# The second block woven by tile: gating first, then the dilated attention from the last tile, with each tile's norms and projection beside the next tile's heads

## What was changed

The weight items of `w_in` are taken in the order gate v, u, q, k, v. The layer norm of the gate's v, the spatial matmuls and the gating products move from the attention's steps into the projections. The gating norms of all four tiles move ahead of the attention too. The attention runs from tile 3 down to tile 0, and its loop has 28 steps in place of 19: at fixed steps behind a tile's last unit follow its attention norm, its output projection, the norm of that, the addition, and the feed-forward norm. The four items of `w_out` are held through the loop. The scaled and masked scores and their maximum are formed by one instruction per head (with the opposite sign, which the exponential's scale of -1 undoes) in place of two and a `tensor_reduce` per unit. In every RMS norm of the kernel, the inverse root is formed by ScalarE alone as exp(-0.5 ln(mean + eps)), in place of VectorE, ScalarE's square root and VectorE's reciprocal. Some buffers and gain rows get other places.

```diff
+        BACKWARD = list(reversed(range(TILES)))
+        units2 = [(tile, c) for tile in BACKWARD for c in range(4)]
+
+        NORMED, TURNED, PROJECTED, COPIED, ADDED, SCALED, HALVED = (
+            [4 * r + s for r in range(TILES)] for s in (7, 8, 9, 10, 11, 12, 15))
+        STEPS2 = HALVED[-1] + 1
...
-            token_major(("qk", 0), xt, 2, by_tile_ready(pre_norm), lambda tile: ("qk_made", 0, tile))
-            token_major(("qk", 1), xt, 2, by_tile_ready(pre_norm), lambda tile: ("qk_made", 1, tile))
-            token_major(("v2",), xt, 2, by_tile_ready(pre_norm), lambda tile: ("v2_made", tile))
+            def token_major_all(job, made):
+                token_major(job, xt, 2, by_tile_ready(pre_norm), lambda tile: (made, *job[1:], tile))
+
+            token_major_all(("v_gate",), "v_gate_made")
...
+            for g in range(8):
+                bank = claim("all", ("spatial", g), ("gated", g))
...
+            mark("banks_filled", "gates_mixed")
+            token_major_all(("qk", 1), "qk_made")
+            token_major_all(("v2",), "v2_made")
+            mark("banks_filled", "projected")
+            turn_norm(gate_norm, BACKWARD[0])
+            turn_norm(gate_norm, BACKWARD[1])
...
+            turn_norm(gate_norm, BACKWARD[2])
+            turn_norm(gate_norm, BACKWARD[3])
...
-            for s in range(len(units2) + 3):
...
+            held = [take() for _ in range(4)]
+            y2_banks = [None, None]
+
+            def project_gating(tile):
+                for half in range(2):
+                    n, w = held[2 * half + 1]
+                    wait_item(n)
+                    y2_banks[half] = claim("fill", ("y2", half, tile), ("y2_made", tile, half))
+                    pe.wait_ge(*at(*gate_norm.done(tile)))
+                    for c in range(4):
+                        done = mm3(y2_banks[half], [of_tile(h, 4 + c, tile) for h in xt],
+                                   [h[:, c * 512:(c + 1) * 512] for h in w], c == 0, False)
+                    if tile == BACKWARD[-1]:
+                        done.then_inc(*up("items_used", "item_used", n))
+
+            def project_attention(tile):
+                for half in range(2):
+                    n, w = held[2 * half]
+                    wait_item(n)
+                    pe.wait_ge(*at(*attn_norm.done(tile)))
+                    for c in range(4):
+                        done = mm3(y2_banks[half], [of_tile(h, c, tile) for h in xt],
+                                   [h[:, c * 512:(c + 1) * 512] for h in w], False, c == 3)
+                    done.then_inc(*up("banks_filled", "y2", half, tile))
+                    if tile == BACKWARD[-1]:
+                        mark("banks_filled", "item_used", n)
+
+            for s in range(STEPS2):
                 if s < len(units2):
                     scores2(s)
+                if 0 <= s - 3 < len(units2):
+                    values2(s - 3)
                 if 0 <= s - 2 < len(units2):
                     turn_probabilities2(s - 2)
-                if s >= 3:
-                    values2(s - 3)
-                if 9 <= s < 13:
-                    mix(2 * (s - 9))
-                    mix(2 * (s - 9) + 1)
...
-            mark("banks_filled", "all_turned")
...
-            token_major(("y2", 0), xt, 2, lambda c, tile: attn_norm.done(tile), lambda tile: ("y2_made", tile, 0))
...
-            def turn_post(step):
...
-            token_major_by_tile(("y2", 1), xt, 2, lambda c, tile: attn_norm.done(tile), lambda tile: ("y2_made", tile, 1),
-                                turns(6, TILES, 2), turn_post)
+                for r, tile in enumerate(BACKWARD):
+                    if s == HALVED[r]:
+                        turn_norm(ff_norm, tile, "fill")
+                    if s == PROJECTED[r]:
+                        project_attention(tile)
+                    if s == TURNED[r]:
+                        turn_norm(attn_norm, tile, "fill")
+                        project_gating(tile)
...
-                             accum_out=stats[:, tile:tile + 1]).then_inc(*up("norm_squares", "squares", norm.tag, tile))
-
-            def norm_root(norm, tile):
-                act.wait_ge(*at("variance", norm.tag, tile))
-                A.activation(stats[:, 4 + tile:5 + tile], stats[:, 4 + tile:5 + tile], ACT.Sqrt).then_inc(
...
+            def norm_inverse(norm, tile):
+
+                act.wait_ge(*at("squares", norm.tag, tile))
+                act.wait_ge(*at("epsilon_set"))
+                A.activation(norm.stats("logarithm", tile), norm.stats("squares", tile), ACT.Ln, scale=1.0 / norm.width,
+                             bias=epsilon[:, EPS.index(norm.eps):EPS.index(norm.eps) + 1]).then_inc(*up("norm_inverses"))
+                act.wait_ge(*now("norm_inverses"))
+                A.activation(norm.stats("inverse", tile), norm.stats("logarithm", tile), ACT.Exp, scale=-0.5).then_inc(
+                    *up("norm_inverses", "inverse", norm.tag, tile))
...
+            A.dma_start(ln_rows[:, :], ln_rows_src).then_inc(*up("ln_rows_in", "ln_rows_in", by=16))
+            A.dma_start(w_sp[:, :, :], t["w_spatial"]).then_inc(*up("spatial_in", "spatial_in", by=16))
...
+            for tile in range(TILES):
+                A.activation(v_gate[:, tile, :], filled("v_gate", tile), ACT.Gelu,
+                             accum_out=v_mean[:, tile:tile + 1]).then_inc(*up("v_gate_made", "v_gate_made", tile))
...
+            for tile in range(TILES):
+                A.activation(u_gate[:, tile, :], filled("u_gate", tile), ACT.Gelu).then_inc(
+                    *up("u_made", "u_made", tile))
+            act.wait_ge(*at("v_squares"))
+            A.activation(stats[:, 4:8], stats[:, 0:4], ACT.Ln, scale=1.0 / W2,
+                         bias=epsilon[:, EPS.index(LN_EPS):EPS.index(LN_EPS) + 1]).then_inc(*up("norm_inverses"))
+            act.wait_ge(*now("norm_inverses"))
+            A.activation(stats[:, 8:12], stats[:, 4:8], ACT.Exp, scale=-0.5).then_inc(*up("norm_inverses", "v_inverse"))
...
+            norm_scale(gate_norm, BACKWARD[0])
+            norm_scale(gate_norm, BACKWARD[1])
...
+            norm_high(gate_norm, BACKWARD[0])
+            norm_scale(gate_norm, BACKWARD[2])
+            norm_high(gate_norm, BACKWARD[1])
+            norm_scale(gate_norm, BACKWARD[3])
...
+            norm_high(gate_norm, BACKWARD[2])
+            norm_high(gate_norm, BACKWARD[3])
+            act.wait_ge(*at("gates_mixed"))
+            A.dma_start(g_pm[:, :], g_pm_src).then_inc(*up("g_pm_in", "g_pm_in", by=16))
+            split_next()
...
-            for s in range(len(units2) + 3):
+            for s in range(STEPS2):
...
-                if s == 4:
-                    act.wait_ge(*at("v_variance"))
-                    A.activation(stats[:, 4:8], stats[:, 4:8], ACT.Sqrt).then_inc(*up("v_root", "v_root"))
...
-                    if k == 1:
...
+                for r, tile in enumerate(BACKWARD):
+                    if s == HALVED[r]:
+                        norm_high(ff_norm, tile)
+                    if s == SCALED[r]:
+                        norm_scale(ff_norm, tile)
+                    if s == COPIED[r]:
+                        for half in range(2):
+                            bank = filled("y2", half, tile)
+                            if r >= 2:
+                                act.wait_ge(*at("mixed2", BACKWARD[r - 2]))
+                            A.activation(y2[r % 2][:, half * 512:(half + 1) * 512], bank, ACT.Copy).then_inc(
+                                *up("y2_made", "y2_made", tile, half))
                         norm_square(post_norm, tile)
-                    if k == 1:
-                        norm_root(post_norm, tile)
-                    if k == 3:
-                        norm_scale(ff_norm, tile)
-                    if k == 5:
-                        norm_high(ff_norm, tile)
-
-            post = turns(6, TILES, 2)
-            for tile in range(TILES):
-                A.activation(y2[:, tile, 512:1024], filled("y2", 1, tile), ACT.Copy).then_inc(
-                    *up("y2_made", "y2_made", tile, 1))
-                post_step(post[2 * tile])
-                post_step(post[2 * tile + 1])
...
+                        norm_inverse(post_norm, tile)
+                    if s == TURNED[r]:
+                        norm_high(attn_norm, tile)
+                    if s == NORMED[r]:
+                        norm_scale(attn_norm, tile)
+            for _ in range(3):
+                split_next()
...
@@ -1918,8 +1944,42 @@
...
+            split_next()
+            split_next()
+            dve.wait_ge(*at("v_gate_made", TILES - 1))
+            V.tensor_scalar(v_mean, v_mean, -1.0 / W2, None, ALU.mult).then_inc(*up("centred"))
+            for n in range(TILES):
+                v = v_gate[:, n, :]
...
+            mark("centred", "v_squares")
+            split_next()
+            split_next()
+            for n in range(TILES):
+                v = v_gate[:, n, :]
...
```

(212 more changed lines are left out.)

142 lines of the change are left out of this document (32 added, 110 removed).

## The program it belongs to

```python
h = rms_norm(x, pre_mix_norm)
q, k, v_a, u, v_s = split(h @ w_in)               # five parts of width 512
q, k = partial_rotary(q), partial_rotary(k)       # 8 heads of 64
attn = dilated_mixture_attention(q, k, v_a)       # causal, every query tile sees all earlier key tiles
u = gelu(u); v = layer_norm(gelu(v_s))            # over 512
mixed_v = einsum('gij,bnjgc->bnigc', tril(w_spatial), v) + b_spatial   # 8 groups, chunks of 128 tokens
sgu = u * mixed_v
mixed = concatenate([rms_norm(attn), rms_norm(sgu)])
x = x + rms_norm(mixed @ w_out)
h = rms_norm(x, pre_ffn_norm)
x = x + rms_norm((silu(h @ w_gate) * (h @ w_up)) @ w_down)
```

## Where the time went without the edit

| what | before |
| --- | --- |
| median of 3 runs | 2395.78 us (2391.69 to 2396.37) |
| profiled execution: own time, span | 2393.23 us, 2391.5 us |
| TensorE matmul busy | 2240.9 us (94%) |
| VectorE busy | 1516.1 us (63%) |
| ScalarE busy | 987.5 us (41%) |
| GpSimd busy | 603.6 us (25%) |
| granted TensorE clock, mean | 0.965 |

### Profiler output for the unedited kernel

How to read it: one execution, slowest core, us unless ns; L and a number is a source line. 1 busy time by engine, 2 the same in 40 slices (tenths; PEclk the granted TensorE clock), 3 DMA queues, 4 the chain that set the end, 5 groups by cost and what they waited for, 6 DMA issues and landing times.

```text
span 2391.5 us, 27206 instructions
## 1 busy us (share of the span) xinstructions
PE 2240.9 (94%) x11009; PEld 1924.9 (80%) x11009; DVE 1516.1 (63%) x2307; ACT 987.5 (41%) x1434; POOL 603.6 (25%) x337
## 2 busy tenths in 40 slices
PE   6999998999899999989999999999899777999998
PEld 5756887889899999978888888888678556888887
DVE  3575345799998988847767777887842844332233
ACT  3453333333348998833333333323333434222322
POOL 1000002335453444414524434443210012000000
PEclk9999999999899999989999999999999768999999
DMA  3102233226357989987888888999422102222222
GB/s 148 54 18 70 94 123 115 71 89 211 115 176 281 345 337 356 344 291 286 318 300 307 318 295 330 367 355 357 177 80 88 36 12 76 97 97 96 99 96 81
DMA packets 127549, 448.63 MB, mean 188 GB/s; under 512 B 9408, under 2 KB 58688, under 8 KB 98752
## 3 DMA queue, kind: packets, MB, share of 16 engines
q1 hardware_dynamic: 31536, 225.46, 26.5%
q0 software_dynamic: 36864, 134.23, 15.4%
q10 hardware_dynamic: 59024, 87.20, 10.2%
HBM read 403.86 MB, written 42.99 MB: 187 GB/s over the span
## 4 chain that ended last, share of the span: by engine, by line
PE 62%; DVE 22%; ACT 8%; DMA 4%; issue 3%; ACTq 0%; POOL 0%; DVEq 0%
PE bank L432 19%; PE bank L433 19%; PE bank L434 19%; ACT hot_w L1163 2%; ACT staged L1178 2%; DMA row_xt_high<-in_u_experts,row_i 2%; ACT high L924 2%; DVE low L1436 2%; DVE hot L1785 1%; DVE resid L1700 1%; DMA raw<-in_v_experts 1%; DVE top_i L1648 1%; DVE key_score L1650 1%; PE bank L584 1%; DVE top_i L1654 1%
## 5 line engine op out<-in xcount | busy, mean ns | idle before, releaser
L1436 DVE TENSOR_TENSOR low<-raw,high 128x2048 fp32r<-128x2048 f32 x183 | 419.6, 2297 | 539.5 <-ACT high L924 538.2
L432 PE MATMUL bank<-xt_high,high 128*128 128x384 f32 (+1 forms) x1736 | 640.2, 369 | 28.4 <-ACT hidden L1118 11.6
L433 PE MATMUL bank<-xt_low,high 128*128 128x384 f32 (+1 forms) x1736 | 626.0, 361 | 0.0
L434 PE MATMUL bank<-xt_high,low 128*128 128x384 f32 (+1 forms) x1736 | 625.8, 361 | 0.0
L924 ACT ACTIVATE high<-raw 128x2048 fp32r<-128x2048 f32 x211 | 402.6, 1912 | 282.6 <-DMA raw<-in_weights 145.8
L432 PEld LDWEIGHTS bank<-xt_high,high 128*128 128x128 f32 x1736 | 331.0, 191 | 70.2 <-issue 37.6
L434 PEld LDWEIGHTS bank<-xt_high,low 128*128 128x128 f32 x1736 | 330.2, 190 | 28.5
L433 PEld LDWEIGHTS bank<-xt_low,high 128*128 128x128 f32 x1736 | 331.2, 191 | 26.9 <-issue 0.2
L432 PE MATMUL bank<-high,weight_high 128*128 128x512 f32 x768 | 299.1, 389 | 1.2 <-DVE weight_low L1826 1.1
L433 PE MATMUL bank<-low,weight_high 128*128 128x512 f32 x768 | 299.0, 389 | 0.0
L434 PE MATMUL bank<-high,weight_low 128*128 128x512 f32 x768 | 299.0, 389 | 0.0
(11 more groups left out here) (256 smaller groups left out, 3205.6 us busy)
## 6 DMA issues: line engine op xcount, KB each, us to landing
raw<-in_weights SPq DMA_DIRECT2D x83, 1024.0 KB, 4.8
raw<-in_u_tiles SPq DMA_DIRECT2D x64, 1024.0 KB, 6.6
raw<-in_v_experts SPq DMA_DIRECT2D x64, 1024.0 KB, 7.5
expert_gates<-staged ACTq DMA_DIRECT2D x12, 2048.0 KB, 10.5
gate_in<-expert_gates ACTq DMA_DIRECT2D x32, 768.0 KB, 11.4
spilled_hidden<-hidden ACTq DMA_DIRECT2D x20, 768.0 KB, 7.8
hidden<-spilled_hidden ACTq DMA_DIRECT2D x20, 768.0 KB, 9.2
resid<-in_x SPq DMA_DIRECT2D x4, 512.0 KB, 6.4
```

The costliest lines, as they stand in the source:

```text
L432: T.matmul(o, l[0], r[0], start=first, stop=False)
L433: T.matmul(o, l[0], r[1], start=False, stop=False)
L434: return T.matmul(o, l[1], r[0], start=False, stop=last)
L1436: V.tensor_tensor(low_items[n % RING][:, :], raw_items[n % RING][:, :], high_items[n % RING][:, :].bitcast(F32), ALU.subtract).then_inc(*u ...
```

## Timing with the edit

New time over old: 1.0168, so slower.

The changed kernel takes 2431.87 us (median of 6 runs, 2427.73 to 2446.17) against 2396.07 us for the kernel before on the same chips. The ratio is 1.0168, with a 95% interval of 1.0146 to 1.019. It was forecast at 2364 us, faster; it is slower by 36 us.

The account below looks back on a forecast made before the run. Where the change acts, chains rather than any single engine were to bound the kernel. 81 + 19 + 28 + 2 + 7 = 137 us against 167, 30 us less, and some 2 us from norms elsewhere gave 2364 us (2343 to 2385).

Parts of the forecast that it names:

- the price of the inverse: Inverse root in all norms: the forecast included no cost for table loads of its logarithms and exponentials.
- the shorter norm chains outside the rewoven stretch: Norms elsewhere in the kernel: their shorter chains were to give back some 2 us.
- its rival: Some 35 norms: each logarithm and exponential reloads ScalarE's table, two loads of 1.3 us, 2425 us; chance of slower 0.05.
- The second term: End of the projections to the feed-forward's first matmul, woven with attention: 137 us against 167, 30 us less.
- The gap ahead of the loop: Before the attention loop: tile 3 needs all keys turned and ScalarE copies them late, a new gap of 7 us.
- The heads with three tiles of projection beside them: Woven attention: matmuls 44 us, projection 32 us, turns 5 us, so 81 us; 19 us more for waits and clock.
- The last tile's tail: Behind the loop, covered by nothing: attention norm, 5 us of projection, squares, addition, norm, turn, low parts; 28 us.
- the first items of the feed-forward: Feed-forward's start: its first items are split behind the last norm, 2 us.
- the norms behind the attention: Stretch behind the attention, from 1936.6 us: norms fill about 21 us with TensorE busy only 8.95 of 20 us.
- VectorE's maxima: In the attention: the change takes 13.1 us of maxima out of it.

## Afterwards

### Why the prediction was wrong

**The main cause of the measured 36 us more: the norms' new inverse root reloads ScalarE's table twice per tile.** Every norm of the kernel forms exp(-0.5 ln(mean + eps)), and the trace has a load of 1.28 us ahead of each of the 36 logarithms and another ahead of each of the 36 exponentials, 92.4 us in all. With Identity in the logarithm's place, everything else as in the change, 4 of these 72 loads were left and the kernel took 2375.2 us in place of 2431.9. With the new inverse alone on the old order it took 2450.5 us in place of 2393.9. So the loads cost 57 us in the new order, and the whole new inverse 57 us in the old one. That is less than the 92 us that they fill, since part of them lay where ScalarE would have waited or where the other engines did not wait for it.

**Where they cost.** More than half lies outside the part that was rewoven. Up to the second block's first projection product it is 1764.2 us in the change against 1737.3 us without the logarithm's table: 27 us, of which the norms between the two blocks are the bulk: eight norms follow one another there, their stretch takes 49 us in place of 30, and ScalarE was busy 37.2 of the 49 us. From there to the feed-forward's first product it is 288.6 against 262.8 us: 26 us. From there to the end it is 4 us, four last norms with both loads in the chain.

**The step that failed: the price of the inverse.** The prediction counted 2 us of gain for the shorter norm chains outside the rewoven stretch and put the table loads of the logarithms and exponentials at nothing; it left them to its rival, with a chance of 0.05 for slower. They measured 57 us. That rival was priced nearly rightly: two loads of 1.3 us in some 35 norms, 2425 us, 61 us above the forecast; measured were 36 norms, 57 us for the loads and 2432 us. What was wrong was the weight. No row showed both functions served by one table, and rows of the kernel before pointed the other way: loads of 1.28 us stood at square roots, exponentials, Gelus, the sigmoid, the sine and the Silu, 22 in all. With no row for the cheap case, the dear one should have had at least half the chance.

The Trainium skill, "ScalarE: Activation LUTs", section "Table sets: the hidden batching unit", says that a logarithm followed by an exponential needs one load, because one set holds both. This case's trace does not agree: 36 pairs have 72 loads. Whatever set is taken for the logarithm here, the next exponential loads again. By that rule the change would, as an estimate, have come out near the 2375 us of the kernel without the logarithm's table. The measurement decides.

**The second term: the woven stretch was mis-sized.** It was put at 30 us less from the end of the projections to the feed-forward. Freed of the loads (Identity for the logarithm) it gave 18 us (262.8 us from the first projection product to the feed-forward, against 281.0 before). Taken apart:

- The gap ahead of the loop was put at 7 us. Measured without the loads: 121.8 us from the first projection product to the first score against 113.9 us, 7.9 us. Right in size; TensorE turns tiles for most of this gap and stands idle for 3.3 us of it.
- The heads with three tiles of projection beside them were put at 81 us of work and 19 us of waiting and lower clock, 100 us. Measured: from 1859.1 to 1957.9 us, 98.8 us. Right in size.
- The last tile's tail, which nothing covers, was put at 28 us and the first items of the feed-forward behind it at 2 us, 30 us. Measured: from 1957.9 to 2000.1 us, 42 us. This is the term that failed. It supposed that the last tile's attention norm starts when its last values are there. In the program VectorE first scales and adds the tile before (1.29 + 2.18 us) and squares the sum (2.17 us), and only then takes the last tile's squares, at 1966.1 us. Then the last tile's projections ran in part at the lower clock, 0.43 us a product in place of 0.23 for 12 products from 1969.3 us, 2.4 us more, after a stretch of 11 us with TensorE busy 2.0 us. Putting those squares ahead of the addition started them 7 us earlier and shortened the stretch by 6.6 us in the trace; the medians of the times moved by 7 us too, with intervals that overlap. The order and the clock together make some 9 of the 12 us; the rest is open.

**What was right.** That the norms behind the attention were exposed time that could be covered, that VectorE's maxima would go (13.1 us; the instruction that took them over costs 17.0 us with its read-outs, against the 13.9 us of the masking before), and that the change without the loads is faster: 0.9924 of the time before (0.9908 to 0.9941), and on another chip 0.9947 (0.9923 to 0.9971). The shorter norm chains' 2 us are too small to be told from the spread of the runs.

**What stays open.** How the part of the projection's tail that runs at the lower clock could be saved was not tried, nor the whole weave with the old inverse root or with one that needs no table, so no kernel with the right results and the gain was timed. Why a logarithm and an exponential do not share a table here was not looked into.

### What to carry to other kernels

Before a formula is moved to ScalarE, list the functions that it calls in order and look in a trace for a table load between each two of them; where no trace has the pair, price a load for every change, and multiply by how often the chain passes it. A helper that all norms share carries its price into every stage, also into those that the change was not about: here a change to the attention's order lost more than half of the loads' 57 us (27 ahead of it, 4 behind it) outside of it. When work of one tile is woven beside another's, read each engine's queue at the last tile: the chain that nothing covers should stand first in it.

### What the runs showed of the hardware that was not expected

- The load for the logarithm ran ahead of the wait for its operand (2037.54 us, with the logarithm itself at 2042.25 us), so it was free where ScalarE had to wait anyway. The load for the exponential stood each time between the logarithm and the exponential that needs its result.
- A change of table cost 1.28 us and nothing visible beside it: the instruction behind a load started 0.01 us after its end (2033.38 + 1.28, then 2034.67 us in the changed kernel), and the load itself 0.02 us after the end of the work before it. The Trainium skill, "ScalarE: Activation LUTs", section "What ACT_TABLE_LOAD costs", gives about 1283 ns for the load, which agrees, and about 1380 ns of drain on top of it, which this trace does not show.
- The same program without the logarithm's table took from 2365.9 to 2399.0 us on one chip. In the slowest of these the granted clock was 0.55 over the first 50 us of the woven stretch, where an execution of 2371.6 us on another chip had 0.91, and TensorE was busy for 40 us on end at 0.50 before it rose.
